# Two tiles ahead in the first norm and router, with mixing weights loaded during the merge

## The chip, the cores and the metric

The kernel runs on the 8 cores of one Trainium2 chip. Each core takes half of the tokens of one batch element (2048 of 4096). No core waits for another. The metric is the time of the slowest core in microseconds on the device.

## The reference

One layer of a diffusion backbone on `x` (4, 4096, 1024): a mixing sub-layer (retention and convolution branches, gated and merged) and a mixture of 32 experts. The part around the change is the end of the first and the start of the second:

```
mixed = ga * y_a + gb * y_b                  # the merge
mix   = mixed @ w_mix_out + b_mix_out        # mixing product
h     = layernorm(ALPHA * x + gt_m * mix, ln1_g, ln1_b)
u     = h * (1 + sc_f) + sh_f
grp   = softmax(u @ w_router_grp + b_router_grp)   # router, 4 groups
exp   = u @ w_router_exp + b_router_exp            # router, 4 x 8 experts
# top group, then top 2 experts in it; each expert is a SwiGLU of width 512
out   = layernorm(ALPHA * h + gt_f * moe(u), ln2_g, ln2_b)
```

## The kernel before

Five engines have a program each, written out by hand: TensorE (`pe`), VectorE (`v`), ScalarE (`act`), GpSimd (`pool`) and SyncE (`sp`). `pool` and `sp` mostly issue DMAs. An engine does its instructions in the written order and waits on named semaphores; `fence(n)` makes all five wait for each other. The stages follow each other with fences between them; three matter here.

**Merge (`p3c_*`).** 32 steps: 8 blocks of 128 output channels, each for 4 blocks of 512 tokens. A step is 16 + 16 + 8 products of 128x512 (gates, retention branch, convolution branch) and three VectorE operations that write the merged `comb` (bf16, [128, 8, 2048]). `RB` is a pair of buffers of 2 MB for the retention branch, one load for each 4 steps; `p_y` counts steps. POOL loads weights, then converts the last experts' weights to bf16 in HBM, and has nothing more to do after that.

**First norm and router (`p3d_*`).** It loops over NT = 16 tiles of 128 tokens. For a tile, TensorE makes the mixing product (`mix`: two halves of 512 columns, eight products of 128x512 and one bias product each, into `PS[0]` and `PS[1]`). VectorE multiplies by `gtm` out of PSUM (L1440), adds `ALPHA * x` (L1443, `x` from the pair `X3`), and has the sum in `HP`. `norm` follows: statistics on VectorE (L1449 to L1452), logarithm and exponential on ScalarE (L1384, L1386), one small VectorE operation (L1455), and the normalized rows `HN` by ScalarE (L1392). VectorE makes from them `h1` in `HP` (L1458, L1460) and the experts' input `U2` (L1463, L1467), which POOL stores. TensorE transposes `HN` in eight pieces (L1361, `PS[2]` and `PS[3]`), ScalarE evicts them with scale and shift to `T32` (L1402, eight instructions), TensorE multiplies by the router weights `wr32` in float32 (L1367), and VectorE adds the router bias into `Lall` (L1475).

The order of the work in each engine, with t the tile:

```
TensorE   mix(0);  for t: mix(t+1), transposes(t), router product(t)
VectorE   setup; mix(0); norm(0);  for t: mix(t+1), Lall(t), norm(t+1)
ScalarE   norm(0);  for t: T32(t), norm(t+1)
```

The stage begins with loads. POOL issues the mixing weights `wmo` (2 MB in bf16, converted from float32 on the way) and their bias `bmb`. SP issues eight loads, most of them rows of 4 KB that are broadcast to 128 partitions (0.5 MB each), and then the tiles of `x`. TensorE waits for all of them, transposes `frow`, and VectorE makes the setup out of it: `fcol`, the columns `gs8` and `bs8`, the rows `gsrow` and `bsrow` (L1416 to L1429). After the loop comes a chain of small VectorE operations that orders tokens by expert (`p3d_route_*`).

**Experts (`p4_*`).** 63 tiles of 128 gathered token slots, with an indirect load of expert weights (3 MB) for each new expert.

Of the kernel before, what the change touches and what calls it, by code (L numbers as in the profile page):

```python
# [13 lines left out]
D = 1024  # L14
# [1307 lines left out]


def p3d_sp(K, S, sp):
    sp.dma_start(out=K.l1g[:], in_=K.ln1g.partition_broadcast(128)).then_inc(S("d_p3d"), 16)
    sp.dma_start(out=K.l1b[:], in_=K.ln1b.partition_broadcast(128)).then_inc(S("d_p3d"), 16)
    sp.dma_start(out=K.wr32[:], in_=K.w_rt.rearrange("(k p) c -> p k c", p=128)).then_inc(S("d_p3d"), 16)
    sp.dma_start(out=K.brt[:], in_=K.b_rt.partition_broadcast(128)).then_inc(S("d_p3d"), 16)
    sp.dma_start(out=K.bsrow[:], in_=K.mod_d[:, 3 * D:4 * D].partition_broadcast(128)).then_inc(S("d_p3d"), 16)
    sp.dma_start(out=K.gsrow[:], in_=K.mod_d[:, 4 * D:5 * D].partition_broadcast(128)).then_inc(S("d_p3d"), 16)  # L1330
    sp.dma_start(out=K.gtm[:], in_=K.mod_d[:, 2 * D:3 * D].partition_broadcast(128)).then_inc(S("d_p3d"), 16)
    sp.dma_start(out=K.frow[:], in_=K.mod_d[0, 3 * D:5 * D].rearrange("(j p) -> j p", p=128)).then_inc(S("d_p3d"), 16)
    for tile in range(NT):
        if tile >= 2:
            sp.wait_ge(S("v_hp"), 3 * (tile - 1))
        sp.dma_start(out=K.X3[tile % 2][:], in_=K.xo[tile * 128:(tile + 1) * 128, :]).then_inc(S("d_x3%d" % (tile % 2)), 16)


def p3d_pe(K, S, pe):
    pe.wait_ge(S("d_wmo"), 32)  # L1340
    pe.wait_ge(S("d_p3d"), 128)
    pe.transpose(K.PS[2][:, 0:16], K.frow[:], K.ident[0:16, 0:16]).then_inc(S("p_fc"), 1)
    pe.wait_ge(S("v_sc1"), 1)

# [10 lines left out]
    def route(tile):  # L1355
# [57 lines left out]
def p3d_dve(K, S, v):  # L1413
    v.wait_ge(S("d_p3d"), 128)
    v.wait_ge(S("p_fc"), 1)
    v.tensor_copy(K.fcol[:], K.PS[2][:, 0:16]).then_inc(S("v_sc1"), 1)  # L1416
    v.wait_ge(S("v_sc1"), 1)
    v.tensor_scalar_add(K.sc1f[:], K.fcol[:, 8:16], 1.0).then_inc(S("v_sc1"), 1)
    v.wait_ge(S("v_sc1"), 2)
    v.tensor_tensor(K.gs8[:], K.fm[:, R_L1G:R_L1G + 8], K.sc1f[:], ALU.mult).then_inc(S("v_gs"), 1)  # L1420
    v.tensor_tensor(K.bs8[:], K.fm[:, R_L1B:R_L1B + 8], K.sc1f[:], ALU.mult).then_inc(S("v_gs"), 1)
    v.wait_ge(S("v_gs"), 2)
    v.tensor_tensor(K.bs8[:], K.bs8[:], K.fcol[:, 0:8], ALU.add).then_inc(S("v_gs"), 1)
    v.tensor_scalar_add(K.gsrow[:], K.gsrow[:], 1.0).then_inc(S("v_gs"), 1)
    v.wait_ge(S("v_gs"), 4)
    v.tensor_tensor(K.tmprow[:], K.l1b[:], K.gsrow[:], ALU.mult).then_inc(S("v_gs"), 1)
    v.wait_ge(S("v_gs"), 5)
    v.tensor_tensor(K.bsrow[:], K.bsrow[:], K.tmprow[:], ALU.add).then_inc(S("v_gs"), 1)
    v.tensor_tensor(K.gsrow[:], K.l1g[:], K.gsrow[:], ALU.mult).then_inc(S("v_gs"), 1)  # L1429
    v.wait_ge(S("v_gs"), 7)  # L1430
# [420 lines left out]
def build_program():  # L1851
# [48 lines left out]
    with es:  # L1900
# [5 lines left out]
        def pair(name, shape, dt, stack):  # L1906
            return [sb("%s%d" % (name, i), shape, dt, stack) for i in range(2)]
# [405 lines left out]
```

## Time and profile before

| | us |
|---|---|
| median of 3 runs | 2921.9 (2917.79 to 3019.23) |
| the profiled execution | 2919.4 |
| span of its slowest core (core 1) | 2918.3 |
| spans of the 8 cores | 2866.9 to 2918.3 |
| TensorE busy, core 1 | 2011.8 |
| VectorE busy, core 1 | 1329.5 |
| ScalarE busy, core 1 | 981.5 |
| first norm and router stage, core 1 | 1898.3 to 2153.9 |

All rows are those of core 1. In the profile PE is TensorE, DVE VectorE, ACT ScalarE, POOL GpSimd and SP SyncE; L1367 is line 1367 of the kernel before. Times of a view count from the start of the span.

### The profile page before, as it was taken

The page shows a single profiled execution, that of the slowest core. Times are in us where ns is not written, and L with a number is a line of the kernel's source. Part 1 is how long each engine was busy: PE and PEld are TensorE (multiplying, and loading weights), DVE is VectorE, ACT ScalarE, POOL GpSimd, SP SyncE. Part 2 cuts the span into 40 slices and gives each one's busy share as a digit, 9 for nine tenths or more (in the row PEclk, how much of TensorE's full clock was granted, in tenths as well). Part 3 has the DMA queues.
Part 4 walks back from the last instruction along what each step waited for, and adds up shares of the span by engine and source line. Part 5 has one row for each costly group of instructions (what it writes and reads, how often), then busy time and mean ns, then how long its engine had stood idle before and what let it go on. Part 6 is the DMA issues. An engine that isn't in the chain of part 4 may idle for free.

```text
span 2918.3 us, 35425 instructions; the slowest of 8 cores (2866.9 to 2918.3 us)
## 1 busy us (share of the span) xinstructions
PE 2011.8 (69%) x9559; PEld 919.6 (32%) x9559; DVE 1329.5 (46%) x2446; ACT 981.5 (34%) x1870; POOL 578.1 (20%) x939
## 2 busy tenths in 40 slices
PE   4879387777878873598646898947733788777600
PEld 2434133333333331244212343424421344333200
DVE  4954255555555554234625321246673233222376
ACT  2951334433433342223985311113310122111122
POOL 0000123333333323210010020000001334333200
PEclk8989798999888886699868998967756899898855
DMA  8548977878789679849929699342206888988755
GB/s 167 158 93 139 160 86 88 109 100 105 90 107 118 77 96 116 102 52 109 118 53 132 108 126 127 65 125 101 98 33 209 254 267 236 273 272 230 275 209 187
DMA packets 252525, 406.33 MB, mean 139 GB/s; under 512 B 77359, under 2 KB 196811, under 8 KB 246060
## 3 DMA queue, kind: packets, MB, share of 16 engines
q0 software_dynamic: 208496, 297.61, 60.2%
q1 hardware_dynamic: 43838, 106.44, 12.5%
q8 instruction: 87, 1.43, 0.2%
q14 instruction: 104, 0.85, 0.1%
HBM read 587.48 MB, written 169.37 MB: 259 GB/s over the span
## 4 chain that ended last, share of the span: by engine, by line
PE 41%; DMA 18%; DVE 12%; issue 11%; ACT 11%; POOL 3%; POOLq 2%; DVEq 1%; ACTq 0%; SPq 0%
DMA sb_we<-we_s,sb_widx 10%; PE pp_ps L745 6%; PE pp_ps L1736 4%; PE pp_ps L1042 4%; PE pp_ps L757 3%; ACT sb_z L1107 3%; PE pp_ps L1352 3%; PE pp_ps L1256 3%; PE pp_ps L1262 2%; PE pp_ps L1367 2%; POOLq L91 2%; PE pp_ps L1748 2%; DMA sb_rb<-retT_s 2%; PE pp_ps L469 2%; ACT sb_tt L1402 2%
## 5 line engine op out<-in xcount | busy, mean ns | idle before, releaser
L1736 PE MATMUL pp_ps<-sb_we,sb_xt 128*128 128x512 bf16 x1008 | 270.6, 430 | 110.2 <-DMA sb_we<-we_s,sb_widx 109.9
L745 PE MATMUL pp_ps<-sb_wvg,sb_u_own 128*128 128x512 bf16 x1024 | 298.3, 444 | 41.2 <-DMA sb_wq<-w_in 41.1
L1817 DVE TENSOR_TENSOR sb_hb<-sb_sgm,pp_ps 128x512 bf16<-128x512 f32 x63 | 43.3, 687 | 339.7 <-PE pp_ps L1736 309.2
L1736 PEld LDWEIGHTS pp_ps<-sb_we,sb_xt 128*128 128x128 bf16 x1008 | 105.1, 108 | 252.2 <-issue 173.1
L745 PEld LDWEIGHTS pp_ps<-sb_wvg,sb_u_own 128*128 128x128 bf16 x1024 | 108.3, 110 | 178.8 <-issue 102.6
L1781 ACT ACTIVATE sb_sgm<-pp_ps 128x512 f32<-128x512 f32 x63 | 37.6, 597 | 299.8 <-PE pp_ps L1736 294.6
L1107 ACT ACTIVATE sb_z<-pp_ps,sb_cwp 32x512 bf16<-32x512 f32 x96 | 133.4, 1389 | 13.2 <-PE pp_ps L1067 10.8
L1042 PE MATMUL pp_ps<-sb_wvg,sb_u_own 128*128 128x512 bf16 x512 | 124.5, 387 | 11.4 <-DMA sb_bz<-b_in 11.4
L829 ACT ACTIVATE sb_r<-sb_ot,sb_rs 128x256 bf16<-128x256 f32 x128 | 64.9, 507 | 198.7 <-POOL sb_rs L642 198.6
L640 POOL TENSOR_SCALAR sb_rv<-sb_mv 128x1 f32<-128x1 f32 x128 | 28.4, 222 | 496.8 <-DVE sb_mv L939 496.8
L1303 DVE TENSOR_TENSOR sb_ga<-pp_ps,sb_ga 128x512 f32<-128x512 f32 x32 | 22.1, 691 | 226.7 <-PE pp_ps L1265 218.0
L1683 POOL DMA_INDIRECT sb_we<-we_s,sb_widx x63 | 63.1, 1001 | 297.7 <-PE pp_ps L1748 296.6
L1774 ACT ACTIVATE sb_xt<-pp_pse 128x1024 bf16<-128x1024 bf16 x63 | 64.5, 1024 | 166.8 <-PE pp_pse L1724 165.2
L1748 PE MATMUL pp_ps<-sb_we,sb_hT 128*128 128x512 bf16 x504 | 119.0, 379 | 1.2 <-DVE sb_hT L1823 1.2
L1067 PE MATMUL pp_ps<-sb_Z,sb_dg 128*128 128x512 bf16 x288 | 85.5, 458 | 41.1 <-ACT sb_z L1107 33.3
L1808 DVE TENSOR_TENSOR sb_y<-pp_ps,sb_gtf 128x512 f32<-128x512 f32 x126 | 87.0, 691 | 52.5 <-PE pp_ps L1748 50.3
L712 PE MATMUL pp_psb<-sb_cstb,sb_r 128*128 128x128 bf16 x256 | 37.7, 233 | 105.0 <-ACT sb_r L829 104.8
L1284 ACT ACTIVATE sb_ga<-pp_ps,sb_fm 128x512 f32<-128x512 f32 x32 | 22.0, 687 | 229.7 <-PE pp_ps L1256 229.6
L951 DVE CAST sb_vv<-pp_ps 128x256 bf16<-128x256 f32 x128 | 53.8, 420 | 96.2 <-PE pp_ps L746 95.2
L816 ACT ACTIVATE sb_L<-sb_Sl 128x256 bf16<-128x256 f32 x120 | 49.9, 416 | 133.6 <-DVE sb_Sl L903 133.6
L1367 PE MATMUL pp_ps<-sb_wr,sb_tt 128*128 128x36 f32 x256 | 57.0, 404 | 52.7 <-ACT sb_tt L1402 52.7
L924 DVE SCALAR_TENSOR_TENSOR sb_T_<-pp_ps,sb_fm,sb_coso 128x512 f32<-128x512 f32 x64 | 48.0, 751 | 91.0 <-ACT sb_qb L853 91.0
(353 smaller groups left out, 4277.2 us busy)
## 6 DMA issues: line engine op xcount, KB each, us to landing
we_s<-w_exp_gate POOLq DMA_DIRECT2D x32, 1024.0 KB, 24.1
we_s<-w_exp_up POOLq DMA_DIRECT2D x32, 1024.0 KB, 32.3
we_s<-w_exp_down POOLq DMA_DIRECT2D x32, 1024.0 KB, 39.4
sb_rb<-retT_s SPq DMA_DIRECT2D x8, 2048.0 KB, 33.2
sb_yg<-y_s SPq DMA_DIRECT2D x32, 512.0 KB, 6.5
sb_wvg<-w_in POOLq DMA_DIRECT2D x24, 512.0 KB, 19.2
sb_xt<-xa SPq DMA_DIRECT2D x18, 512.0 KB, 4.8
sb_xt<-xo SPq DMA_DIRECT2D x16, 512.0 KB, 4.1
```

What stands on the lines that cost most here:

```text
L745: pe.matmul(pv[:], lhsT=K.u_own[:, k, c * 128:(c + 1) * 128], rhs=W["wvg"][:, k, :], start=(k == 0), stop=False)
L757: ins = pe.matmul(K.PSQ[:], lhsT=wt[:, k, :], rhs=K.u_own[:, k, blk * 512:(blk + 1) * 512], start=(k == 0), stop=(k == 7))
L829: act.activation(K.R16[b % 2][:], K.OT[b % 2][:], AF.Copy, scale=K.RS[b % 2][:, 0:1]).then_inc(S("a_r16"), 1)
L1042: pe.matmul(pz[:], lhsT=K.u_own[:, k, nb * 512:(nb + 1) * 512].rearrange("p (n f) -> p n f", f=4)[:, :, p], rhs=wz[:, k, :], start=(k == 0 ...
L1067: ins = pe.matmul(pc[:], lhsT=K.DG[:, g % DGR, x * 128:(x + 1) * 128], rhs=K.Z[:, g, x:x + ZN], start=(x == 0), stop=(x == 8))
L1107: act.activation(p3a_out(K, g, q), K.PS[g % 6][32 * q:32 * q + 32, :], AF.Identity, bias=K.cwp[32 * q:32 * q + 32, 36 * NG + g:36 * NG + g ...
L1256: ins = pe.matmul(K.PS[4 + q][:], lhsT=W["wg"][:, k, q * 128:(q + 1) * 128], rhs=K.u_own[:, k, bs], start=(k == 0), stop=(k == 7))
L1352: pe.matmul(K.PS[half][:], lhsT=K.comb[:, k, ts_], rhs=K.wmo[:, k, hs], start=(k == 0), stop=False)
L1367: ins = pe.matmul(K.PS[4 + tile % 2][:, 0:36], lhsT=K.T32[tile % 2][:, dt, :], rhs=K.wr32[:, dt, :], start=(dt == 0), stop=(dt == 7))
L1736: ins = pe.matmul(K.PS[j][:], lhsT=X[:, k * 128:(k + 1) * 128], rhs=W[:, j * 4096 + k * 512:j * 4096 + (k + 1) * 512], start=(k == 0), sto ...
L1748: ins = pe.matmul(K.PS[2 + half][:], lhsT=K.HT[i % 2][:, f * 128:(f + 1) * 128], rhs=W[:, c0:c0 + 512], start=(f == 0), stop=(f == 3))
L1808: v.tensor_tensor(K.Y[i % 3][:, half * 512:(half + 1) * 512], K.PS[2 + half][:], K.gtf[:, half * 512:(half + 1) * 512], ALU.mult).then_inc ...
```

## The change

The mixing weights and their bias are loaded by POOL at the end of its part in the merge, behind a wait for step 28, into the first of the two `RB` buffers. SP loads `gtm` first, then two tiles of `x`, and the other seven loads behind these, with semaphores of their own for `gtm` and `frow`. TensorE makes the mixing products of tiles 0 and 1 ahead of the loop and in the loop that of t+2, between the transposes and the router product of t. VectorE combines tile 0 before the setup and runs `mix` and `norm` two tiles ahead. ScalarE runs `norm` two tiles ahead. `HP` becomes three buffers. To make room, `rt_A` and `rt_B`, operands of the routing chain, become views of `u_own`, which is not read any more in this stage.

```
TensorE   mix(0); frow; mix(1);  for t: transposes(t), mix(t+2), router product(t)
VectorE   mix(0); setup; norm(0); mix(1); norm(1);  for t: mix(t+2), Lall(t), norm(t+2)
ScalarE   norm(0); norm(1);  for t: T32(t), norm(t+2)
```

```diff
@@ p3c_pool
     for ex in range(EX_P2 + 9, NE):
         conv_experts(K, S, pool, ex)
+    pool.wait_ge(S("p_y"), 28)
+    pool.dma_start(out=K.wmo, in_=K.w_mo.rearrange("(k p) c -> p k c", p=128)).then_inc(S("d_wmo"), 16)
+    pool.dma_start(out=K.bmb[:], in_=K.b_mo).then_inc(S("d_wmo"), 16)
@@ p3d_pool
-    pool.dma_start(out=K.wmo[:], in_=K.w_mo.rearrange("(k p) c -> p k c", p=128)).then_inc(S("d_wmo"), 16)
-    pool.dma_start(out=K.bmb[:], in_=K.b_mo).then_inc(S("d_wmo"), 16)
@@ p3d_sp
-    (l1g, l1b, wr32, brt, bsrow, gsrow, gtm, frow on d_p3d)
+    sp.dma_start(out=K.gtm[:], in_=K.mod_d[:, 2 * D:3 * D].partition_broadcast(128)).then_inc(S("d_gtm"), 16)
     for tile in range(NT):
+        if tile == 2:
+            (frow on d_frow; l1g, l1b, gsrow, bsrow, wr32, brt on d_p3d)
         if tile >= 2:
             sp.wait_ge(S("v_hp"), 3 * (tile - 1))
         sp.dma_start(out=K.X3[tile % 2][:], in_=K.xo[...]).then_inc(S("d_x3%d" % (tile % 2)), 16)
@@ p3d_pe
     pe.wait_ge(S("d_wmo"), 32)
-    pe.wait_ge(S("d_p3d"), 128)
-    pe.transpose(K.PS[2][:, 0:16], K.frow[:], K.ident[0:16, 0:16]).then_inc(S("p_fc"), 1)
-    pe.wait_ge(S("v_sc1"), 1)
...
     mix(0)
+    pe.wait_ge(S("d_frow"), 16)
+    pe.transpose(K.PS[2][:, 0:16], K.frow[:], K.ident[0:16, 0:16]).then_inc(S("p_fc"), 1)
+    mix(1)
+    pe.wait_ge(S("d_p3d"), 96)
+    pe.wait_ge(S("v_sc1"), 1)
     for tile in range(NT):
-        if tile + 1 < NT:
-            mix(tile + 1)
+        turn(tile)                # the transposes, split off from route
+        if tile + 2 < NT:
+            mix(tile + 2)
         route(tile)
@@ p3d_act
-    act.wait_ge(S("v_gs"), 3)
     norm(0)
+    norm(1)
+    act.wait_ge(S("v_gs"), 3)
     for tile in range(NT):
...
-        if tile + 1 < NT:
-            norm(tile + 1)
+        if tile + 2 < NT:
+            norm(tile + 2)
@@ p3d_dve
-    (setup, behind d_p3d 128 and p_fc)
-        hp = K.HP[i2]
-        if tile >= 2:
-            v.wait_ge(S("d_h1%d" % i2), 16 * (tile // 2))
+        hp = K.HP[tile % 3]
+        if tile >= 3:
+            v.wait_ge(S("d_h1%d" % (tile % 3)), 16 * (tile // 3))
...
+    v.wait_ge(S("d_gtm"), 16)
     mix(0)
+    v.wait_ge(S("d_p3d"), 96)
+    v.wait_ge(S("p_fc"), 1)
+    (setup)
     norm(0)
+    mix(1)
+    norm(1)
     for tile in range(NT):
-        if tile + 1 < NT:
-            mix(tile + 1)
+        if tile + 2 < NT:
+            mix(tile + 2)
         v.wait_ge(S("p_L"), tile + 1)
         v.tensor_tensor(K.Lall[:, tile, :], K.PS[4 + tile % 2][:, 0:36], K.brt[:], ALU.add).then_inc(S("v_L"), 1)
-        if tile + 1 < NT:
-            norm(tile + 1)
+        if tile + 2 < NT:
+            norm(tile + 2)
@@ build_program
+            K.RB = pair("rb", [128, 16, 512], BF16, pY)
+            K.wmo = K.RB[0][:].rearrange("p (k h) c -> p k (h c)", h=2)
-                K.HP = pair("hp", [128, D], F32, p3d)
+                K.HP = [sb("hp%d" % i, [128, D], F32, p3d) for i in range(3)]
+                K.rt_A = K.u_own[:, 0:3, :]...
+                K.rt_B = K.u_own[:, 4:6, :]...
```

## Rows read from the trace of the kernel before

**Rows 1.** The page, part 1: busy us, share of the span, instructions.
```profile
PE 2011.8 (69%) x9559; PEld 919.6 (32%) x9559; DVE 1329.5 (46%) x2446; ACT 981.5 (34%) x1870; POOL 578.1 (20%) x939
```

**Rows 2.** Chain in order of time, end of the merge: start us, us, what.
```profile
1885.47 1.73 PE pp_ps L1265 x8
...
1894.10 1.74 PE pp_ps L1265 x8
```

**Rows 3.** The same view, entry, one turn of the loop, exit.
```profile
1899.64 25.41 DMA sb_bmb<-b_mix_out
...
1969.16 2.91 ACT sb_tt L1402 x8
1972.32 3.42 PE pp_ps L1367 x16
1975.73 3.41 PE pp_ps L1352 x8
...
1979.58 1.83 PE pp_ps L1352 x8
1981.72 1.04 PE pp_ps L1361 x8
...
2143.29 1.25 ACT sb_hn L1392
2144.78 1.95 PE pp_ps L1361 x8
...
2150.03 3.61 PE pp_ps L1367 x16
```

**Rows 4.** Timeline, VectorE in one tile; in brackets idle us before and releaser.
```profile
1971.27 1.28 DVE L1440 TENSOR_TENSOR sb_hp<-pp_ps,sb_gtm 128x512 f32<-128x512 f32 x2
...
1975.84 0.20 DVE L1475 TENSOR_TENSOR sb_Lall<-pp_ps,sb_brt 128x36 f32<-128x36 f32 x1 [1.96 <-PE pp_ps L1367]
...
1980.10 1.23 DVE L1458 TENSOR_TENSOR sb_hp<-sb_hn,sb_l1g 128x1024 f32<-128x1024 f32 x1 [1.60 <-ACT sb_hn L1392]
```

**Rows 5.** Timeline, the start of the stage.
```profile
1925.65 0.17 DVE L1416 COPY sb_fcol<-pp_ps 128x16 f32<-128x16 f32 x1 [27.50 <-PE pp_ps L1342]
...
1929.91 1.22 DVE L1429 TENSOR_TENSOR sb_gsrow<-sb_l1g,sb_gsrow 128x1024 f32<-128x1024 f32 x1
...
1935.21 0.69 DVE L1449 BATCH_NORM_STATS2 sb_st<-sb_hp 128x6 f32<-128x512 f32 x1
...
1939.19 1.24 ACT L1392 ACTIVATE sb_hn<-sb_hp,sb_nmr,sb_rs 128x1024 f32<-128x1024 f32 x1 [0.42 <-DVE sb_nmr L1455]
```

**Rows 6.** DMA, 1898 to 1926: queue with packets, MB, share; loads, us to landing.
```profile
q1 hardware_dynamic: 2224, 3.84, 49.6%
...
sb_wmo<-w_mix_out POOLq DMA_DIRECT2D x1, 2048.0 KB, 24.1
...
sb_l1g<-ln_g SPq DMA_DIRECT2D x1, 512.0 KB, 5.2
...
sb_frow<-mod_s SPq DMA_DIRECT2D x1, 8.0 KB, 17.4
```

**Rows 7.** Windows: us, busy of PE, PEld, DVE, ACT, POOL; clock, DMA share, GB/s.
```profile
1860.00:1880.00 20.00, 20.00 (x94) 9.08 (x93) 5.35 (x8) 2.53 (x4) 0.00 (x0) 1.00 0.02 4
...
2061.50:2065.10 3.60, 3.54 (x19) 1.71 (x18) 2.36 (x2) 1.04 (x1) 0.00 (x0) 1.00 0.00 0
2065.10:2068.30 3.20, 0.00 (x0) 0.00 (x0) 3.03 (x5) 2.91 (x8) 0.57 (x2) 0.97 0.41 164
2068.30:2072.00 3.70, 3.66 (x17) 3.58 (x18) 1.84 (x3) 0.00 (x0) 0.51 (x1) 0.50 0.43 107
2072.00:2075.20 3.20, 3.20 (x9) 0.97 (x7) 1.76 (x5) 0.50 (x2) 0.00 (x0) 0.54 0.32 129
```

**Rows 8.** Lines of VectorE, 1938 to 2150: busy, mean ns, idle before and releaser.
```profile
L1475 DVE TENSOR_TENSOR sb_Lall<-pp_ps,sb_brt 128x36 f32<-128x36 f32 x15 | 2.9, 196 | 25.7 <-PE pp_ps L1367 25.7
```

**Rows 9.** The page, part 5: the experts' first product, same columns.
```profile
L1736 PE MATMUL pp_ps<-sb_we,sb_xt 128*128 128x512 bf16 x1008 | 270.6, 430 | 110.2 <-DMA sb_we<-we_s,sb_widx 109.9
```

More of the change, by code:

```diff
@@ L1310, in p3d_pool @@
 def p3d_pool(K, S, pool):
-    pool.dma_start(out=K.wmo[:], in_=K.w_mo.rearrange("(k p) c -> p k c", p=128)).then_inc(S("d_wmo"), 16)
-    pool.dma_start(out=K.bmb[:], in_=K.b_mo).then_inc(S("d_wmo"), 16)
     for tile in range(NT):
         pool.wait_ge(S("v_h1"), 2 * (tile + 1))
-        pool.dma_start(out=K.h1_d[tile * 128:(tile + 1) * 128, :], in_=K.HP[tile % 2][:]).then_inc(S("d_h1%d" % (tile % 2)), 16)
+        pool.dma_start(out=K.h1_d[tile * 128:(tile + 1) * 128, :], in_=K.HP[tile % 3][:]).then_inc(S("d_h1%d" % (tile % 3)), 16)
         pool.wait_ge(S("v_u2"), 2 * (tile + 1))
         pool.dma_start(out=K.u2_d[tile * 128:(tile + 1) * 128, :], in_=K.U2[tile % 2][:]).then_inc(S("d_u2%d" % (tile % 2)), 16)
-    pool.wait_ge(S("d_h10"), 128)
-    pool.wait_ge(S("d_h11"), 128)
+    for q in range(3):
+        pool.wait_ge(S("d_h1%d" % q), 16 * ((NT - q + 2) // 3))
     pool.wait_ge(S("d_u20"), 128)
@@ L1324, in p3d_sp @@
 def p3d_sp(K, S, sp):
[L1325 to L1332, printed above, removed]
-    for tile in range(NT):
+    sp.dma_start(out=K.gtm[:], in_=K.mod_d[:, 2 * D:3 * D].partition_broadcast(128)).then_inc(S("d_gtm"), 16)
+    for tile in range(NT):
+        if tile == 2:
+            sp.dma_start(out=K.frow[:], in_=K.mod_d[0, 3 * D:5 * D].rearrange("(j p) -> j p", p=128)).then_inc(S("d_frow"), 16)
+            sp.dma_start(out=K.l1g[:], in_=K.ln1g.partition_broadcast(128)).then_inc(S("d_p3d"), 16)
+            sp.dma_start(out=K.l1b[:], in_=K.ln1b.partition_broadcast(128)).then_inc(S("d_p3d"), 16)
+            sp.dma_start(out=K.gsrow[:], in_=K.mod_d[:, 4 * D:5 * D].partition_broadcast(128)).then_inc(S("d_p3d"), 16)
+            sp.dma_start(out=K.bsrow[:], in_=K.mod_d[:, 3 * D:4 * D].partition_broadcast(128)).then_inc(S("d_p3d"), 16)
+            sp.dma_start(out=K.wr32[:], in_=K.w_rt.rearrange("(k p) c -> p k c", p=128)).then_inc(S("d_p3d"), 16)
+            sp.dma_start(out=K.brt[:], in_=K.b_rt.partition_broadcast(128)).then_inc(S("d_p3d"), 16)
         if tile >= 2:
@@ L1353, in mix, with turn @@
             pe.matmul(K.PS[half][:], lhsT=K.ones1, rhs=K.bmb[0:1, hs], start=False, stop=True).then_inc(S("p_mx"), 1)
-    def route(tile):
+    def turn(tile):
         pe.wait_ge(S("a_hn"), tile + 1)
@@ L1362, in route @@
         ins.then_inc(S("p_tT"), 1)
+    def route(tile):
         pe.wait_ge(S("a_t32"), tile + 1)
@@ L1391, in norm @@
             act.wait_ge(S("v_u2"), 2 * (tile - 1))
-        act.activation(K.HN[i2][:], K.HP[i2][:], AF.Identity, bias=K.NM3[i2][:, 0:1], scale=K.RS3[i2][:, 0:1]).then_inc(S("a_hn"), 1)
+        act.activation(K.HN[i2][:], K.HP[tile % 3][:], AF.Identity, bias=K.NM3[i2][:, 0:1], scale=K.RS3[i2][:, 0:1]).then_inc(S("a_hn"), 1)
+    norm(0)
+    norm(1)
     act.wait_ge(S("v_gs"), 3)
-    norm(0)
     for tile in range(NT):
@@ L1413, in p3d_dve @@
 def p3d_dve(K, S, v):
[L1414 to L1430, printed above, removed]
     def mix(tile):
         i2 = tile % 2
-        hp = K.HP[i2]
-        if tile >= 2:
-            v.wait_ge(S("d_h1%d" % i2), 16 * (tile // 2))
+        hp = K.HP[tile % 3]
+        if tile >= 3:
+            v.wait_ge(S("d_h1%d" % (tile % 3)), 16 * (tile // 3))
         for half in range(2):
@@ L1446, in norm @@
         i2 = tile % 2
-        hp = K.HP[i2]
+        hp = K.HP[tile % 3]
         v.wait_ge(S("v_hp"), 3 * tile + 3)
@@ L1467, in norm @@
         v.tensor_tensor(K.U2[i2][:], K.tmprow[:], K.bsrow[:], ALU.add).then_inc(S("v_u2"), 1)
+    v.wait_ge(S("d_gtm"), 16)
     mix(0)
+    v.wait_ge(S("d_p3d"), 96)
+    v.wait_ge(S("p_fc"), 1)
+    v.tensor_copy(K.fcol[:], K.PS[2][:, 0:16]).then_inc(S("v_sc1"), 1)
+    v.wait_ge(S("v_sc1"), 1)
+    v.tensor_scalar_add(K.sc1f[:], K.fcol[:, 8:16], 1.0).then_inc(S("v_sc1"), 1)
+    v.wait_ge(S("v_sc1"), 2)
+    v.tensor_tensor(K.gs8[:], K.fm[:, R_L1G:R_L1G + 8], K.sc1f[:], ALU.mult).then_inc(S("v_gs"), 1)
+    v.tensor_tensor(K.bs8[:], K.fm[:, R_L1B:R_L1B + 8], K.sc1f[:], ALU.mult).then_inc(S("v_gs"), 1)
+    v.wait_ge(S("v_gs"), 2)
+    v.tensor_tensor(K.bs8[:], K.bs8[:], K.fcol[:, 0:8], ALU.add).then_inc(S("v_gs"), 1)
+    v.tensor_scalar_add(K.gsrow[:], K.gsrow[:], 1.0).then_inc(S("v_gs"), 1)
+    v.wait_ge(S("v_gs"), 4)
+    v.tensor_tensor(K.tmprow[:], K.l1b[:], K.gsrow[:], ALU.mult).then_inc(S("v_gs"), 1)
+    v.wait_ge(S("v_gs"), 5)
+    v.tensor_tensor(K.bsrow[:], K.bsrow[:], K.tmprow[:], ALU.add).then_inc(S("v_gs"), 1)
+    v.tensor_tensor(K.gsrow[:], K.l1g[:], K.gsrow[:], ALU.mult).then_inc(S("v_gs"), 1)
+    v.wait_ge(S("v_gs"), 7)
     norm(0)
+    mix(1)
+    norm(1)
     for tile in range(NT):
-        if tile + 1 < NT:
-            mix(tile + 1)
+        if tile + 2 < NT:
+            mix(tile + 2)
         v.wait_ge(S("p_L"), tile + 1)
         v.tensor_tensor(K.Lall[:, tile, :], K.PS[4 + tile % 2][:, 0:36], K.brt[:], ALU.add).then_inc(S("v_L"), 1)
-        if tile + 1 < NT:
-            norm(tile + 1)
+        if tile + 2 < NT:
+            norm(tile + 2)
     p3d_route_dve(K, S, v)
@@ L2075, in build_program @@
             K.comb = sb("comb", [128, 8, T], BF16, pY)
+            K.RB = pair("rb", [128, 16, 512], BF16, pY)
+            K.bmb = sb("bmb", [1, D], BF16, pY)
+            K.wmo = K.RB[0][:].rearrange("p (k h) c -> p k (h c)", h=2)
             with contextlib.ExitStack() as p3c:
@@ L2093, in build_program @@
             with contextlib.ExitStack() as p3d:
-                K.wmo = sb("wmo", [128, 8, D], BF16, p3d)
                 K.l1g = sb("l1g", [128, D], F32, p3d)
@@ L2107, in build_program @@
                 K.Lall = sb("Lall", [128, NT, 36], F32, p3d)
-                K.bmb = sb("bmb", [1, D], BF16, p3d)
                 K.gtm = sb("gtm", [128, D], F32, p3d)
@@ L2139, in build_program @@
                 K.rt_oh = sb("rt_oh", [128, 8, 64], BF16, p3d)
-                K.rt_A = sb("rt_A", [128, 32, 192], BF16, p3d)
-                K.rt_B = sb("rt_B", [128, 32, 128], BF16, p3d)
+                K.rt_A = K.u_own[:, 0:3, :].rearrange("p k t -> p (k t)").rearrange("p (a b) -> p a b", b=192)
+                K.rt_B = K.u_own[:, 4:6, :].rearrange("p k t -> p (k t)").rearrange("p (a b) -> p a b", b=128)
                 p3d_pool(K, S, pool)
```

1 line of the change is left out of this document (removed).

## The prediction

> **What bounds the kernel now.** I read the page first: over the whole span TensorE is the busiest engine, at 69% [rows 1], so no engine is full everywhere and the stage has to be looked at by itself. The chain of waits in order of time shows that stage. After the merge (the loop that fills `comb`) it has three parts.
>
> Entry. The merge's last product ends at 1895.84; the chain then stands on DMA for 25.41 us, to 1925.05, for the mixing weights and their bias [rows 2, 3]. All engines wait for that.
>
> Loop, 16 tiles. The chain runs in a ring of ScalarE's eight evictions to `T32` (2.91), router product (3.42 to 3.61), first half of the next mixing product (3.41), its second half (1.83), transposes (1.04), and evictions again [rows 3]. VectorE is in the ring only through what it waits for: in the same tile it stands 1.96 us before `Lall` (L1475), because the router product isn't ready, and 1.60 us before L1458 for ScalarE's normalized rows [rows 4]. From `HN` of tile 0 (1939.19) to `HN` of tile 15 (2143.29) it is 204.1 us, 13.6 a turn [rows 3, 5].
>
> Exit. After `HN` of tile 15, transposes, evictions and router product follow each other with nothing to hide them, and the router product of tile 15 ends at 2153.64, 10.4 us after `HN` starts [rows 3]. The routing chain and the expert stage start from there and are not edited.
>
> So the question is which engine's own order becomes the ring when the tile is looked at two ahead, and what the start and end of a deeper pipeline cost.
>
> **Part 1: mixing weights during the merge.** POOL waits for `p_y` 28 and then issues `wmo` and `bmb`. One merge step takes 8.63 us (1885.47 to 1894.10) [rows 2], and four steps are left at that point, so the issue is at 1895.84 - 4 x 8.63 = 1861.3. The load took 24.1 us with eight other loads beside it [rows 6]; it would land by 1886 at the latest, 10 us before the merge ends. POOL has nothing queued behind it but the fence, for which it otherwise stands idle. The DMA share from 1860 to 1880 is 0.02 [rows 7], so nothing is there to collide with; the last `RB` load was issued four steps earlier. `wmo` takes the first `RB` buffer, whose last reader is step 28. Cost on the path: 0. If the cover were gone it would be those 24.1 us, as now.
>
> **Part 2: the entry.** Before, two things end close together before VectorE's first copy at 1925.65: `bmb` behind `wmo` on POOL's queue at 1925.05, and `frow`, the last of SP's eight, 17.4 us after its issue [rows 3, 5, 6]. With `wmo` gone SP's loads are what is late next: all six of `d_p3d`, since VectorE waits for 96 behind mixing tile 0, and TensorE for it behind mixing tile 1. SP's queue now carries `gtm`, two tiles of `xo`, `frow`, then the six. The same loads, two `xo` tiles included, are the 3.84 MB of the hardware queue, which took 49.6% of 16 engines for 28 us, 13.9 us of work [rows 6]. The first load of 0.52 MB landed in 5.2 us [rows 6], of which 1.9 are its share of that work, so 3.3 us are fixed. Last landing: 1898.3 + 13.9 + 3.3 = 1915.5. Small descriptors of `wr32` and `brt` come at the end of the line, so I take 1916; the bounds are 1913 (less crowding than in the row) and 1925 (SP's landings as late as now). VectorE's setup begins at 1916 instead of 1925.65 [rows 5]: 9.6 us gained.
>
> Before, the setup is followed by mixing tile 0 on VectorE: from the end of the setup at 1931.1 to the first statistics at 1935.21 are 4.0 us [rows 5]. Now that tile is combined while the loads are still landing (`gtm` at about 1903.5, `xo` 2 us later). Gain 4.0 us. The setup's own 5.5 us stay in the path, as do the table load and the steps to `HN` of tile 0.
>
> **Part 3: the loop.** VectorE's order per tile becomes: combine tile t+2, `Lall` of t, norm of t+2. Nothing of its own work is removed, so its tile costs what it costs now without the wait at L1475. That wait is 25.7 us over tiles 0 to 14 in the grouped lines [rows 8]. Some 0.1 us per tile of it stays as the usual hand-over between dependent instructions, so 15 x 0.1 = 1.5 comes off: 24.2 us gained. The tile goes from 204.1 / 15 = 13.6 us to 12.0, and VectorE is then the ring, including the 1.60 us per tile in which it stands for `HN` inside `norm`, which the change doesn't touch.
>
> Does anything else need more than 12.0? Take D as the start of VectorE's turn. `HN` of t+2 ends at D + 6.8 (L1440 at 1971.27, L1458 released at 1980.0, less the 1.96) [rows 4]. ScalarE's order now puts `T32` of t+1 behind that: until D + 9.8. The router product of t+1 ends at D + 13.4 with its slow 3.60; `Lall` of t+1 wants it at D + 12.0 + 2.6 = 14.6. That ring closes in 2.91 + 0.1 + 3.60 + 0.1 + 4.15 (L1475 to the end of `HN`) + 0.1 = 11.0 us, 1.0 less than VectorE's. TensorE alone: router product 3.60, transposes 1.04 to 1.95, mixing 3.41 and 1.83 with two bias products of 0.31 and 0.44 (the gaps behind the halves): 10.6 to 11.5 us [rows 3]. Three rings within 1.4 us of each other: VectorE's is the largest, by a narrow margin.
>
> The other new waits cost nothing. The third `HP` buffer moves the wait for the `h1` store from two tiles to three, and VectorE doesn't stand there now. `xo` is asked for as soon as tile t-2 is combined, one turn ahead. POOL's stores follow VectorE in the same order. `rt_A` and `rt_B` only change their place.
>
> **Part 4: the exit.** Here the deeper pipeline costs. ScalarE does `T32` of tile 14 only behind `HN` of tile 15, so after that `HN` there are two rounds instead of one: 1.3 for `HN`, 2.9 evictions, 0.1, router product of 14 3.6, transposes 1.95, 0.1, evictions 2.9, 0.1, router product of 15 3.6, 0.1 = 16.7 us against 10.4 now. Loss 6.3 us. It would be 2 to 3 less if TensorE's clock were high there; the rows show 0.50 after such idle time, so I take the slow durations.
>
> **Sum.** 9.6 + 4.0 + 24.2 - 6.3 = 31.5 us. The profiled execution took 2919.4 us (span 2918.3 and 1.1 around it), 2.5 under the median of 2921.9. 2919.4 - 31.5 = 2887.9; against the median 2890.4. I say 2890, 1.1% less. A measurement of this kernel tells about 2% from no change, which is 58 us; the forecast lies inside it.
>
> **TensorE's clock, the rule that speaks against the change.** In one turn the granted clock is 0.50 in the router product, 0.54 in the first half of the mixing product, 1.00 in the second half and the transposes, and falls at the end of the 3.2 us in which TensorE is idle [rows 7]: 1.2 GHz for one half of its work, 2.4 GHz for the other. That is why the same eight products take 3.41 and 1.83. The Trainium skill (TensorE: Matmul & The Clock Gate, section "Why this matters for your kernels") advises against long idle gaps between bursts of matmuls, and its section "Part 4: PE-mode transpose" says that transposes don't count as busy for the clock. By the first the shorter gap would keep the clock up, which changes nothing where VectorE is the ring; by the second, transposes now stand between router product and mixing product, and the slow clock could last through the tile, which is rival A.
>
> **Rival A: TensorE becomes the ring at the low clock.** For it: its margin is the narrowest, and the router product leaves the clock at 0.50 now. Against it: TensorE would be without idle time then, and in the rows a first half of 3.4 us of mixing product has been enough to bring 1.00. Price: 3.60 + 1.95 + 2 x 3.9 = 13.4 us per tile, 0.3 under today's, about 4 us gained in the loop instead of 24.2. Saving 11.3: 2910.6. Half of the tiles so: about 2900.
>
> **Rival B: the entry doesn't move**, because SP's broadcasts and small descriptors need the time by themselves. For it: `frow`, a load of 8 KB, took 17.4 us to land, so the queue ahead of it was the time, and that queue stays [rows 6]. Against it: `wmo` took its share of the same 16 engines then. Price 9.6 lost: 2900.
>
> **Rival C, slower: the expert stage gives it back.** TensorE stands 109.9 us there for gathered expert weights, over 63 tiles of 16 products [rows 9]. If the eight cores reached that stage closer together, their gathers would collide more. It decides at 31.5 / 63 = 0.5 us per tile, 29% more waiting; at 1 us per tile the kernel takes 2890 + 63 = 2953. Against it: all cores gain the same 31 us and keep their offsets, and nothing of that stage is issued before its fence.
>
> **Rival D: more than forecast.** The exit overlaps or runs at the high clock, and the loads land at 1913: 5 to 8 us more, 2882 to 2885; with VectorE's hand-overs shorter as well, a little below. An outright larger gain would need VectorE's own turn to shrink, for which no row speaks.
>
> **How the numbers follow.** Forecast with its errors (2882 to 2899) 0.70; A 0.12; B 0.10; C 0.04; D below 2882 0.04. The range must hold 8 in 10: 2878 to 2908, which takes in B and the half-way form of A. Faster by over 2% (under 2863) 0.02: no sum reaches it. Slower by over 2% 0.03, from C. Within 2% 0.95.
>
> **What the profile of the changed kernel would show.** `wmo` issued some 35 us before the merge ends, and TensorE in the mixing product of tile 0 within 2 us of the fence. VectorE's copy of `fcol` at about 18 us after the fence, released by a DMA. Turns of 12.0 us in the loop, no wait before L1475's instruction, and TensorE with 0.4 to 4 us of idle time per turn. `T32` of tile 14 behind `HN` of tile 15 and 16 to 17 us from there to the last `Lall`. A turn near 13.4 with TensorE never idle would be A; `fcol` still 27 us after the fence would be B; a longer wait before the expert product would be C. Wrong altogether it would be if the merge itself became longer.

## The result, and the profile after

| | before | after |
|---|---|---|
| median of 5 runs, us | 2926.73 | 2894.45 |
| ratio after / before, 95% interval | | 0.9884 [0.9854, 0.9914] |
| span of the slowest core in the profile, us | 2918.3 (core 1) | 2895.6 (core 0) |

The kernel became 1.2% faster; 2890 was forecast, in a range from 2878 to 2908. In some executions the cores of one die run at a lower granted clock and take longer; the ratios leave these executions out and so can differ from those of the medians, and since the profile of `late_weights` below is one of them, its stages are those of the other die, cores 0 to 3. The line numbers of after differ: TensorE's mixing product is L1351, transposes L1360, router product L1368; VectorE's combining L1430 and L1433, `h1` and `U2` L1448 to L1457, `fcol` L1463, `Lall` L1485; ScalarE's `HN` L1399, `T32` L1410.

The stage is cut in the same way on every core and in every kernel below: **entry** from SP's first load to the first `HN`, **loop** from the first `HN` to the last, **exit** from there to the last `Lall`. The last column runs from the first to the last start of the experts' first product [rows 9]. Starts were read from each core's trace; the table has the mean of the 8 cores in us.

```
kernel            entry   loop    exit    whole stage   expert products, first to last
before             40.1   204.3   10.5      254.8         510.6
before, again      42.0   204.2   10.5      256.6         507.4
after              25.7   178.5   16.6      220.7         517.7
after, again       25.1   178.5   16.6      220.2         510.0
```

**Entry.** First the timeline of VectorE; the columns are start, us, engine, line, operation, and in brackets the idle time before it with its releaser.

```profile
1898.30 1.29 DVE L1430 TENSOR_TENSOR sb_hp<-pp_ps,sb_gtm 128x512 f32<-128x512 f32 x2 [4.91 <-DMA sb_gtm<-mod_s]
1900.88 1.23 DVE L1433 SCALAR_TENSOR_TENSOR sb_hp<-sb_x,sb_hp 128x1024 f32<-128x1024 f32 x1 [1.29 <-DMA sb_x<-xo]
1911.05 0.17 DVE L1463 COPY sb_fcol<-pp_ps 128x16 f32<-128x16 f32 x1 [8.94 <-DMA sb_brt<-b_router]
```

SP's first load was issued at 1893.51. The first combining stands for `gtm`, not for TensorE, and the copy of `fcol` starts 17.5 us after the first load, released by the last small load, `brt`. The weights aren't among the releasers any more. POOL's issue of them and its landing, in the timeline and in the view of that line:

```profile
1857.09 0.90 POOL L1240 DMA_DIRECT2D sb_rb<-w_mix_out  x1 [111.99 <-PE pp_ps L1268]
```
```profile
DMA to landing us min/median/max: 15.5/15.5/15.5
```

They land at 1872.6, 20 us ahead of the stage, alone on the DMA engines in 15.5 us where they took 24.1 beside SP's loads [rows 6]. The four merge steps that run meanwhile keep their pace of 8.63 us.

**Loop.** One turn of VectorE in after, to be laid beside [rows 4]:

```profile
1998.68 1.28 DVE L1430 TENSOR_TENSOR sb_hp<-pp_ps,sb_gtm 128x512 f32<-128x512 f32 x2
...
2001.20 0.19 DVE L1485 TENSOR_TENSOR sb_Lall<-pp_ps,sb_brt 128x36 f32<-128x36 f32 x1
2001.39 0.69 DVE L1439 BATCH_NORM_STATS2 sb_st<-sb_hp 128x6 f32<-128x512 f32 x1
...
2003.78 0.16 DVE L1445 SCALAR_TENSOR_TENSOR sb_nmr<-sb_mv,sb_rs 128x1 f32<-128x1 f32 x1 [0.79 <-ACT sb_rs L1393]
2005.54 1.23 DVE L1448 TENSOR_TENSOR sb_hp<-sb_hn,sb_l1g 128x1024 f32<-128x1024 f32 x1 [1.60 <-ACT sb_hn L1399]
...
2010.55 1.28 DVE L1430 TENSOR_TENSOR sb_hp<-pp_ps,sb_gtm 128x512 f32<-128x512 f32 x2
```

The turn is 11.87 us. The bracket in front of `Lall` is gone, the two in front of L1445 and L1448 are the same as before. The list of waits shows who waits now: `Lall` has two waits left out of 16 (those of the exit), and TensorE waits for the evictions: 44.6 us, of which 8.0 and 3.3 are the two waits of the exit, so 2.4 a tile in the loop, in turns between 1.6 and 3.5.

```profile
PE pp_ps L1368 <- ACT sb_tt L1410: 44.6, 16, 8.0
...
DVE sb_hp L1448 <- ACT sb_hn L1399: 25.4, 16, 1.6
...
DVE sb_Lall L1485 <- PE pp_ps L1368: 10.0, 2, 8.5
```

**Exit.** The timeline of the last tiles:

```profile
2099.49 1.24 ACT L1399 ACTIVATE sb_hn<-sb_hp,sb_nmr,sb_rs 128x1024 f32<-128x1024 f32 x1 [0.52 <-DVE sb_nmr L1445]
2100.64 2.88 ACT L1410 ACTIVATE sb_tt<-pp_ps,sb_bs,sb_gs 128x128 f32<-128x128 f32 x8
2103.78 3.60 PE L1368 MATMUL pp_ps<-sb_wr,sb_tt 128*128 128x36 f32 x16 [8.03 <-ACT sb_tt L1410]
2107.18 1.95 PE L1360 MATMUL pp_ps<-sb_cst,sb_hn 128*128 128x128 f32 x8
2109.28 2.91 ACT L1410 ACTIVATE sb_tt<-pp_ps,sb_bs,sb_gs 128x128 f32<-128x128 f32 x8 [5.76 <-PE pp_ps L1360]
2112.44 3.60 PE L1368 MATMUL pp_ps<-sb_wr,sb_tt 128*128 128x36 f32 x16 [3.31 <-ACT sb_tt L1410]
2116.15 0.20 DVE L1485 TENSOR_TENSOR sb_Lall<-pp_ps,sb_brt 128x36 f32<-128x36 f32 x1 [8.47 <-PE pp_ps L1368]
```

Two rounds of evictions and router product stand behind the last `HN` where before there was one [rows 3]: 16.7 us.

### The profile page after: what moved, and what is told of

Its sections match the earlier page's. It is cut to its first block, busy times and chain, and to the rows that moved or that the text cites. A ratio compares the mean times of both kernels' runs of the same rounds, so it can differ in the third digit from the quotient of the medians.

```text
span 2895.6 us, 35428 instructions; the slowest of 8 cores (2835.0 to 2895.6 us)
## 1 busy us (share of the span) xinstructions
PE 1990.5 (69%) x9559; PEld 918.4 (32%) x9559; DVE 1330.0 (46%) x2446; ACT 980.2 (34%) x1870; POOL 579.7 (20%) x939
## 4 chain that ended last, share of the span: by engine, by line
PE 40%; DMA 15%; DVE 15%; issue 12%; ACT 10%; POOL 3%; POOLq 2%; DVEq 1%; another core or an unknown queue 1%; ACTq 0%; SPq 0%
DMA sb_we<-we_s,sb_widx 11%; PE pp_ps L745 6%; PE pp_ps L1746 5%; PE pp_ps L1042 4%; PE pp_ps L757 3%; PE pp_ps L1259 3%; ACT sb_z L1107 3%; PE pp_ps L1265 3%; PE pp_ps L469 2%; PE pp_ps L1758 2%; POOLq L91 2%; PE pp_ps L1268 2%; POOL sb_rs L642 1%; ACT sb_r L829 1%; ACT sb_qb L853 1%
## 5 line engine op out<-in xcount | busy, mean ns | idle before, releaser
L903 DVE SCALAR_TENSOR_TENSOR sb_Sl<-sb_Sl,sb_cdec,pp_ps 128x256 f32<-128x256 f32 x112 | 53.4, 476 | 62.9 <-PE pp_ps L690 62.7
```

## Experiments

What was left to show: that each part of the change does what its term says, that VectorE is the ring (the chain of work that leads back to its own start one tile later and sets the length of a turn), and whether the expert stage's 517.7 us belong to the change. The stages of all runs, read as above:

```
kernel              entry   loop    exit    whole stage   ratio to before, 95% interval
late_weights         47.8   178.5   16.7      242.9       0.9939 [0.9907, 0.9971]
weights_only         26.1   204.2   10.5      240.7       0.9935 [0.989, 0.9979]
depth_only           25.8   201.9   16.6      244.3       0.9988 [0.994, 1.0036]
order_only           23.8   205.4   10.4      239.7       0.9953 [0.9898, 1.0009]
dve_plus             24.3   194.8   16.6      235.7       0.992  [0.9885, 0.9956]
pe_plus              24.2   178.5   16.6      219.3       0.9848 [0.9759, 0.9936]
exit_early           24.2   178.9   11.2      214.3       -
filled               11.6   148.7   16.6      176.9       0.9729 [0.9665, 0.9793]
filled_exit          11.7   152.3   11.6      175.6       0.9729 [0.9678, 0.9781]
```

**Weights loaded late again (late_weights).**

```diff
 def p3c_pool
-    pool.wait_ge(S("p_y"), 28)
-    pool.dma_start(out=K.wmo, ...); pool.dma_start(out=K.bmb[:], ...)
 def p3d_pool
+    pool.dma_start(out=K.wmo, ...); pool.dma_start(out=K.bmb[:], ...)
```

> The changed kernel with one part undone: POOL issues the mixing weights and their bias at the start of the stage again. Theory (the weights' landing was the entry's bound): from the stage's first load to the first normalized rows 40 us or more instead of 25.7 (mean of 8 cores), for VectorE's combining of tile 0 now also waits for the weights, the loop unchanged at 178.5, the kernel 14 to 18 us slower than the changed one, about 2910. Rival B (SP's own loads set the entry): entry stays near 26, time unchanged.

The entry went from 25.7 to 47.8, the loop stayed. Rival B is out. 40 or more was expected, and it is more than before's 40.1 and 42.0: VectorE's first combining now waits for the weights, and the setup waits behind it. The copy of `fcol` came 34 to 42 us after the first load on these cores. With late weights the order of the changed kernel is the slower one in the entry.

**Only the weights (weights_only).** The kernel before, with nothing but `wmo` and `bmb` behind step 28 and in `RB`.

> The kernel before with one part of the change alone: mixing weights and bias issued behind step 28 of the merge, everything else as before. Theory (the weights share the 16 engines with SP's eight loads, and without them these land at 18 us): VectorE's first copy at 17 to 18 us after the first load instead of 27 to 29, entry 40.1 - 9.6 = 30.5 us, HN 0 to last Lall 214.7 as before; the kernel 9 to 10 us faster than before. Rival B (SP's loads need their time by themselves): copy still at 24 or more.

The entry fell by 14.0 us to 26.1, where 30.5 was expected; the loop and the exit are those of before. The copy came after 13.2 us (mean), earlier than the 17 to 18 expected. So the early weights make nearly the whole gain of the entry. The rest of the change does two things there. From copy to first `HN` it is 10.0 us in after and 12.9 here, since tile 0 is combined ahead of the setup: 2.9 gained. The copy itself comes later, after 13.8 to 15.8 us in the seven profiles with the new order of loads and early weights: 0.6 to 2.6 lost. The two tiles of `x` ahead of it in SP's queue are the likely reason, but no run separates them. What stays is 0.3 to 2.3 us, for the entry of those seven lies between 23.8 and 25.8. On the slowest core of weights_only, first load and copy in the views of their lines:

```profile
L1326 SPq DMA_DIRECT2D sb_l1g<-ln_g x1: 343/343/343, 1887.0 to 1887.0; - x1
```
```profile
L1417 DVE COPY sb_fcol<-pp_ps x1: 175/175/175, 1902.7 to 1902.7; 128x16 f32<-128x16 f32 x1
```

That is 15.7 us, against 27.4 from first load to copy in the profile of before.

**Two deep without the new order (depth_only).**

```diff
     for tile in range(NT):
-        turn(tile)
         if tile + 2 < NT:
             mix(tile + 2)
+        turn(tile)
         route(tile)
```

> Two tiles deep, but the mixing product of t+2 goes ahead of the transposes of t, so that nothing lies between transposes and router product. Theory: TensorE's own order is the ring, since it waits for the evictions in it: 3.41 + 0.44 + 1.83 + 0.31 + 1.04 + 0.15 + 2.91 + 0.15 + 3.60 = 13.8 us per tile, from the first HN to the last Lall 210 to 216 us (before 214.7, changed 195.1), so the depth alone gains nothing in the loop. Rival (the depth is what removes VectorE's wait): 195, as in the changed kernel.

218.5 us from the first `HN` to the last `Lall`, where 210 to 216 were expected and 195 by the rival. Its chain of waits, one turn:

```profile
1999.85 3.21 PE pp_ps L1368 x16
2003.06 3.41 PE pp_ps L1351 x8
...
2007.01 1.90 PE pp_ps L1351 x8
...
2009.22 1.04 PE pp_ps L1360 x8
...
2010.40 2.91 ACT sb_tt L1410 x8
...
2013.55 3.26 PE pp_ps L1368 x16
```

13.70 us, TensorE with the evictions inside its own order: the ring of before [rows 3]. The depth alone takes 2.4 us off the loop and loses 6.2 in the exit.

**The new order without the depth (order_only).** TensorE does transposes of t, mixing product of t+1, router product of t; all three engines are one tile ahead, as before.

> One tile deep as before, with the mixing product of t+1 between the transposes and the router product of t. Theory: everything is one ring, transposes 1.95, mixing 5.9, router product 3.6, Lall to the end of HN 4.3, hand-overs: 16 us per tile, HN 0 to HN 15 about 240 us (before 204.3, changed 178.5): slower than before. Rival (hiding the evictions is enough by itself): 13.8 less 3.2, bound by VectorE at 12: 180.

Here my theory fell: 205.4 us, not 240, and not slower than before. The chain of one turn:

```profile
2002.48 1.94 PE pp_ps L1360 x8
2004.42 2.73 PE pp_ps L1351 x8
2007.14 0.32 PE pp_ps L1352
2007.46 1.83 PE pp_ps L1351 x8
2009.29 0.33 PE pp_ps L1352
2009.72 0.70 DVE sb_hp L1428
2010.51 1.06 DVE sb_hp L1431
...
2014.64 1.25 ACT sb_hn L1398
...
2016.14 1.94 PE pp_ps L1360 x8
```

13.66 us. I had added the router product to this ring, but it runs beside VectorE's combining (1.98 us, beginning at 2009.54) and isn't in the chain at all. The rival is wrong too: hiding the evictions is not enough, because with this order and one tile of depth the ring goes through mixing product, combining, norm and transposes of the same tile. In before that chain doesn't close within a turn, since the mixing product of t+1 comes a whole turn ahead of the transposes of t+1. So the new order breaks the first ring of about 13.7 us and forms a second of the same length, which the depth then breaks: 204 us with neither, 202 with the depth, 205 with the order, 178.5 with both.

**One more VectorE operation per tile (dve_plus).**

```diff
+        v.tensor_tensor(K.xtra[:], K.HN[i2][:], K.l1g[:], ALU.mult)
         v.tensor_tensor(K.tmprow[:], K.HN[i2][:], K.gsrow[:], ALU.mult).then_inc(S("v_u2"), 1)
```

> The changed kernel with one more VectorE operation per tile, 128x1024 float32 of 1.15 to 1.23 us, into a scratch tile that nobody reads. Theory (VectorE is the ring): HN 0 to HN 15 grows by 15 x 1.15 to 1.23 = 17 to 18 us, to 196. Rival A (TensorE or ScalarE's evictions are the ring): by less than 3 us.

The loop grew by 16.3 us, 1.09 per tile: nearly the whole of the operation, and a little under the 17 to 18 expected. **One more product ahead of each half (pe_plus):**

```diff
+            for k in range(1):
+                pe.matmul(K.PS[half][:], lhsT=K.comb[:, k, ts_], rhs=K.wmo[:, k, hs], start=True, stop=True)
             for k in range(8):
```

> The changed kernel with one more product of 128x512 ahead of each half of the mixing product, two per tile, 0.22 to 0.43 us each, overwritten by what follows. Theory (VectorE is the ring): HN 0 to HN 15 stays at 178.5 within 1 us. Rival A (TensorE is the ring): 14 x 0.43 to 0.86 = 6 to 12 us more.

The loop didn't move, 178.5. `HN` in dve_plus, in pe_plus and in after, first and last start on the slowest core:

```profile
L1399 ACT ACTIVATE sb_hn<-sb_hp,sb_nmr,sb_rs x16: 1239/1239/1241, 1917.7 to 2112.6; 128x1024 f32<-128x1024 f32 x16
```
```profile
L1401 ACT ACTIVATE sb_hn<-sb_hp,sb_nmr,sb_rs x16: 1239/1240/1242, 1917.5 to 2096.0; 128x1024 f32<-128x1024 f32 x16
```
```profile
L1399 ACT ACTIVATE sb_hn<-sb_hp,sb_nmr,sb_rs x16: 1239/1240/1241, 1921.0 to 2099.5; 128x1024 f32<-128x1024 f32 x16
```

194.9, 178.5 and 178.5 us. VectorE is the ring and TensorE has room; rival A is out. TensorE paid for the two products from its waits, 2.0 us a tile against 2.4, and in part from its clock: in every second turn its router product takes 1.95 us here and 2.2 to 2.3 in after.

**Tile 14 evicted ahead of the last norm (exit_early).** ScalarE does the evictions of tiles 13 and 14 and then the norm of 15.

> ScalarE evicts tile 14 ahead of the norm of tile 15 instead of behind its HN. Theory: from HN 15 to the last Lall 10.4 us again instead of 16.6; HN 15 itself comes 2 to 3 us later, since its logarithm stands behind the evictions; first load to last Lall 3 to 4 us shorter than 220.7. Rival: the order of ScalarE doesn't matter there and the exit stays at 16.6.

The exit fell from 16.6 to 11.2 (10.4 expected) and the loop grew by only 0.4, where 2 to 3 were expected: 5 us of stage gained without the entry, which this order doesn't touch. That the exit's loss is in ScalarE's order is shown. Its two runs don't settle the kernel's time.

**VectorE's own waits filled (filled).** The rest of the turn is cut up, so that VectorE has the last operations of t+1 while ScalarE works on t+2, and `Lall` comes last. The statistics of tiles 0 and 1 come ahead of the setup.

```diff
+    for tile in range(NT):
+        mix(tile + 2); stats(tile + 2)      # while tile + 2 < NT
+        h1a(tile + 1)                       # L1448 of t+1, while ScalarE has logarithm and exponential of t+2
+        nmr(tile + 2)
+        rest(tile + 1)                      # the other three of t+1, while ScalarE makes HN of t+2
+        logits(tile)                        # Lall
```

> Beyond the change: VectorE makes h1 and U2 of tile t+1 inside the waits of the norm of t+2, Lall comes last in its turn, and the statistics of tiles 0 and 1 come ahead of the setup. Theory (VectorE's ring includes 1.6 + 0.8 us of waiting for ScalarE): VectorE's turn falls to 9.7 us and TensorE with 10.6 to 11.5 becomes the ring; loop 158 to 172 us instead of 178.5, first load to last Lall 205 to 212 instead of 220.7, the kernel 9 to 16 us faster than the changed one, 2880. Rival (TensorE already shares the ring at 11.9): only the entry gains, 3 to 6 us.

It is faster than both kernels, 2835.77 us median of 7 runs, a ratio of 0.9729 [0.9665, 0.9793] to before. The rival is out, and the theory was too modest: 176.9 us of stage, where 205 to 212 were expected. `HN` of tile 2 and of tile 15 and one place in between, in its timeline:

```profile
1921.90 1.24 ACT L1399 ACTIVATE sb_hn<-sb_hp,sb_nmr,sb_rs 128x1024 f32<-128x1024 f32 x1 [0.76 <-DVE sb_nmr L1448]
...
1973.73 0.68 DVE L1430 TENSOR_TENSOR sb_hp<-pp_ps,sb_gtm 128x512 f32<-128x512 f32 x1
...
1974.73 0.69 DVE L1430 TENSOR_TENSOR sb_hp<-pp_ps,sb_gtm 128x512 f32<-128x512 f32 x1 [0.32 <-PE pp_ps L1352]
1974.85 1.95 PE L1368 MATMUL pp_ps<-sb_wr,sb_tt 128*128 128x36 f32 x16 [0.22 <-ACT sb_tt L1410]
...
2047.27 1.24 ACT L1399 ACTIVATE sb_hn<-sb_hp,sb_nmr,sb_rs 128x1024 f32<-128x1024 f32 x1 [0.76 <-DVE sb_nmr L1448]
```

That is 125.4 us for 13 tiles, 9.6 each, where 10.6 to 11.5 were expected and after has 11.9. Filling the waits is 13 x 2.3 = 29 of the 43.8 us of stage; the other 14 come from the norm of tiles 0 and 1, which now runs while the setup's loads are landing. In windows (us, busy PE, PEld, DVE, ACT, POOL, clock, DMA share, GB/s) the turn at 1974.85 is:

```profile
1974.85:1976.60 1.75, 1.75 (x16) 1.75 (x17) 1.65 (x2) 0.00 (x0) 0.00 (x0) 1.00 0.78 300
1976.63:1977.50 0.87, 0.87 (x10) 0.87 (x10) 0.77 (x3) 0.00 (x0) 0.00 (x0) 1.00 0.00 0
1977.54:1981.50 3.96, 3.96 (x19) 1.48 (x16) 3.86 (x7) 2.09 (x5) 0.00 (x0) 1.00 0.47 137
```

VectorE now waits for TensorE at times (0.32 here), and the list of waits has 9.8 us of it in the stage, 1.7 of them in the entry, so TensorE shares the ring:

```profile
DVE sb_hp L1430 <- PE pp_ps L1352: 9.8, 12, 1.5
```

In this turn TensorE does router product, transposes and both halves at 2.4 GHz (1.95, 1.07, 1.89, 1.90), which I had priced with the slow durations. Every second turn is like it; in the others the router product takes 2.4 to 3.5 and the transposes 1.95:

```profile
1965.93 2.37 PE L1368 MATMUL pp_ps<-sb_wr,sb_tt 128*128 128x36 f32 x16 [2.57 <-ACT sb_tt L1410]
```

With the exit of exit_early besides (filled_exit):

> The kernel with the filled waits and, besides, tile 14 evicted ahead of the norm of tile 15. Theory (the exit's two rounds are still there, 16.6 us): exit near 11, HN 15 up to 2 us later, first load to last Lall 3 to 5 us under the 176.9 of the filled kernel, 172 to 174, the kernel near 2831. Rival (in the shorter turn the eviction of tile 14 holds up the last norm by as much as it saves): 177.

The exit fell by 5.0 us and the loop grew by 3.6: in the shorter turn the last norm waits for the evictions of tile 14, and its `HN` starts 12.2 us behind that of tile 14 instead of 9.3. 1.3 us of stage is all that stays, between theory (3 to 5) and rival (0), and the kernel's ratio is the same.

**Both kernels again (before_again, after_again).**

> The kernel before once more, for its stages. The expert stage (first to last product of the experts) took 510.6 us before and 517.7 in the changed kernel, mean of 8 cores, one execution each. Theory: this is scatter from execution to execution, so a second one of before lies 5 or more from 510.6 or near 517. Rival C (the change makes it longer): it is 508 to 513 again.

> The changed kernel once more, on the chip of the two runs beside it. Theory: entry 24 to 26 us, HN 0 to HN 15 178.5, exit 16.6 again; its expert stage, 517.7 us at first, anywhere between 505 and 518, since that of seven other kernels lay there and it has no part in the change. Rival C (the change lengthens it): 516 or more again.

Before took 507.4 us in the expert stage, after 510.0. The other kernels, late_weights apart, lay between 504.7 (pe_plus) and 511.1 (depth_only). The first profile of after is the highest of all and its second is 8 lower, so rival C, which needed 31 us, isn't borne out; that the stage scatters by up to 8 us from execution to execution is what the runs show. A lengthening by a few us can't be told from that scatter. before_again answered against its own theory, which wanted 5 us or more or near 517: it was 3.2 from the first.

## Why the prediction was right, step by step

- **Weights in the merge: right.** Issued 36.4 us ahead of the first load of the stage (forecast about 35), landed before its end, the merge unchanged.
- **Entry: 13.6 forecast, 14.4 measured (40.1 to 25.7), 16.9 in the second profiles (42.0 to 25.1), but by two terms of the wrong size.** The copy of `fcol` was to come 9.6 us earlier, 18 after the first load. On the profile's slowest core it came after 17.5, but in the mean of the cores after 15.7 and 15.1, which is 11.4 and 13.9 earlier than before. By themselves the early weights moved it from 27.0 to 13.2. So the fixed 3.3 us that I added to 13.9 us of work was too much by about 2; that the work was itself stretched by the weights' share of the DMA engines would fit this, and wasn't measured apart. The term for combining ahead of the setup was 4.0 and is 3.0 from copy to `HN` (mean of the cores), of which the later copy takes back 0.6 to 2.6, a cost that I hadn't entered. That the two errors have opposite signs is luck.
- **Loop: 24.2 forecast, 25.8 measured.** The mechanism was right, VectorE's turn less its wait for the router product. I took 1.5 off for hand-overs that don't arise; the wait of 25.7 us [rows 8] came back whole.
- **Rings: right where it counted, wrong in the margin.** VectorE's is the largest. TensorE was to need 10.6 to 11.5 us a turn, with every router product at 3.60; its work takes 10.1 in one turn and 8.9 in the next, 9.5 on average, so the margin to VectorE's 11.9 was 2.4 us and not a narrow one. That depth alone gains next to nothing followed from the ring that I had written down, through TensorE's order; that the order alone gains nothing comes from a ring that I had not.
- **Exit: 6.3 forecast, 6.2 measured**, with the slow durations of TensorE, as taken.
- **Sum: 31.5 forecast, 34.1 in the stage (254.8 to 220.7; 36.4 in the second profiles), 32.3 between the medians.** The errors of the entry cancelled within it but for 0.8; the rest is the loop's 1.6.
- **TensorE's clock.** One turn of after in windows, same columns as above: transposes, the two halves of the mixing product, idle time, router product:

```profile
1974.49:1976.44 1.95, 1.95 (x10) 1.83 (x11) 1.84 (x4) 0.00 (x0) 0.55 (x1) 0.50 0.36 145
1976.44:1978.90 2.46, 2.46 (x10) 0.80 (x7) 2.15 (x4) 0.00 (x0) 0.00 (x0) 0.78 0.57 135
1978.90:1981.20 2.30, 2.30 (x10) 0.79 (x9) 0.37 (x2) 1.24 (x3) 0.00 (x0) 1.00 0.47 183
1981.24:1984.75 3.51, 0.00 (x1) 0.03 (x1) 2.84 (x3) 3.25 (x9) 0.00 (x0) 0.94 0.00 0
1984.75:1988.15 3.40, 3.40 (x16) 3.40 (x17) 3.17 (x4) 0.00 (x0) 1.08 (x2) 0.50 0.39 154
```

The transposes (first row) now run at 0.50, 1.95 us against 1.04 before [rows 3], and the clock comes back within the first half of the mixing product, whose eight products take 2.3 us behind the transposes against 3.41. So the transposes lost most of what the mixing product gained.

The Trainium skill (TensorE: Matmul & The Clock Gate, section "Part 4: PE-mode transpose") says that transposes don't count as busy for the clock; by that rule they'd leave it low behind the router product, and the trace agrees: 0.50 through them. It proves little, as the clock stood at 0.50 before they began, and in the filled kernel's turn, where it stood at 1.00, it stayed there through them.

Its other advice, on idle gaps (section "Why this matters for your kernels"), fits two of the turns: behind 3.5 us without work the clock is 0.50 here, and in the filled kernel's turn, where TensorE waited 0.22 us for the evictions, it stays at 1.00. The next turn of after fits less well. TensorE waits 1.72 us, the router product starts at 1.00, and the clock falls while it runs:

```profile
1996.62:1997.50 0.88, 0.88 (x8) 0.88 (x9) 0.74 (x1) 0.00 (x0) 0.53 (x1) 1.00 0.00 0
1997.50:1998.70 1.20, 1.20 (x10) 1.20 (x10) 1.17 (x2) 0.00 (x0) 0.00 (x0) 0.71 0.74 297
```

None of it moved the time of the loop, because TensorE isn't its ring. In the exit its slow durations (two router products of 3.60 and transposes of 1.95 us) stand in the path, as priced.

## What to carry to other kernels

Write the turn of each engine in its own order and add up every ring, of the kernel as it is and of each part of the change by itself: here the new order broke a ring of 13.7 us and formed another of 13.7, and only together with the depth did it gain 26 us. Price the exit of a deeper pipeline from the in-order engine that serves two tiles (6 us here), and look next for the waits inside the engine that has become the ring: filling them gave 29 us of loop, more than order and depth did. When a load leaves a crowd of loads, measure the others alone before you add up their parts: here 18 us were added up and 13.2 came.

## What the runs showed of the hardware

- A 2 MB load with conversion on POOL's queue and eight loads on SP's slow each other: the first took 20.2 to 26.0 us together (8 cores of before) and 13.1 to 17.2 alone (8 cores of after). The last of SP's eight landed 25.9 us after the first was issued together, on core 1 of before; alone, in weights_only, VectorE's copy behind them came after 13.2 us (mean of 8 cores).
- An added VectorE operation of 128x1024 float32 in a run of independent ones costs 1.09 us per tile, less than its 1.22 in the timeline: the operation behind it starts 1.13 us after it does.
- The float32 router product of 128x36 took 3.60 us at a granted clock of 0.50 and 1.95 at 1.00; eight float32 transposes 1.95 and 1.07.
